# The order of the projections ahead of the first period of a hybrid decoder layer

## The diff under test

Ahead of the first period, `sq`, `k` and `vs` of group 0 come right behind its `f` and `q`; then group 1's transposes, `v` and `gg` of group 0, and then the projections of group 1, whose `q` stands behind its `k`. Group 1's norms, the gate arithmetic of both groups, and the steps of recurrence, attention and closing of group 0 get other places on the scale.

```diff
     r = inproj_steps(1)
-    other = [(("n1", 1, j), 4.0 + 2.0 * j) for j in range(G)]
-    dense = p["f"] + p["q"] + [(("n1T", 1, j), 0.6) for j in range(G)] + r["q"]
-    t = sum(w for _, w in dense)
-    dense += p["sq"] + p["k"] + p["vs"] + r["sq"] + r["k"] + p["v"] + p["gg"] + r["vs"] + r["v"] + r["f"] + r["gg"]
-    other += spread(gate_steps(0), t - 1.0, t + 17.0)
+    other = [(("n1", 1, j), 13.0 + 2.0 * j) for j in range(G)]
+    dense = p["f"] + p["q"] + p["sq"] + p["k"] + p["vs"] + [(("n1T", 1, j), 0.6) for j in range(G)]
+    dense += p["v"] + p["gg"] + r["sq"] + r["k"] + r["q"] + r["vs"] + r["v"] + r["f"] + r["gg"]
+    other += spread(gate_steps(0), 13.9, 28.0)
     for j in range(G):
-        other += tile_steps(LINEAR, 0, j, t + 20.0 + 8.0 * j, 0.9)
-        other += tile_steps(SOFTMAX, 0, j, t + 10.6 + 9.6 * j, 0.92)
-        other += tile_steps(CLOSING, 0, j, t + 17.0 + 8.2 * j, 0.9)
-    other += spread(gate_steps(1), t + 49.0, t + 58.0)
+        other += tile_steps(LINEAR, 0, j, 29.0 + 9.0 * j)
+        other += tile_steps(SOFTMAX, 0, j, 24.4 + 10.2 * j, 0.92)
+        other += tile_steps(CLOSING, 0, j, 24.5 + 9.5 * j)
+    other += spread(gate_steps(1), 73.0, 79.0)
     order += merge(dense, other)
```

## The program it belongs to

```python
xn = _rmsnorm(h, ln_mix)
zq, zf, zi, zg, sq, sk, sv = _split(xn @ w_in)
o_hg, S_new = _hgrn2(zq, zf, zi, zg, lb, hg_norm, S0)   # q = silu(zq), f = lb+(1-lb)*sigmoid(zf), out * silu(zg)
o_swa = _swa_prompt(q, k, v, sinks)                     # q, k, v are sq, sk, sv by head
h = h + jnp.concatenate([o_hg, o_swa], axis=-1) @ w_out
u = _rmsnorm(h, ln_mlp) @ w_up
h = h + jnp.square(jax.nn.relu(u)) @ w_down
```

## Where the time went without the edit

| | |
|---|---|
| time, median of 3 runs | 1680.08 us (1679.5 to 1771.87) |
| profiled execution | 1679.31 us, span of its slowest core 1678.2 us |
| PE busy | 1538.1 us (92%) |
| DVE busy | 871.0 us (52%) |
| ACT busy | 690.8 us (41%) |
| POOL busy | 156.5 us (9%) |

### Profiler output for the unedited kernel

One profiled execution on the slowest core, in us unless ns is written; L12 is line 12 of the kernel. 1 busy time (PEld: TensorE's weight loads), 2 busy tenths in 40 slices (PEclk: granted clock), 3 DMA queues, 4 the chain that ended last, 5 costly groups with the idle time before them and its releaser, 6 DMA issues.

```text
span 1678.2 us, 28689 instructions; the slowest of 8 cores (1663.9 to 1678.2 us)
## 1 busy us (share of the span) xinstructions
PE 1538.1 (92%) x9301; PEld 759.7 (45%) x9301; DVE 871.0 (52%) x1894; ACT 690.8 (41%) x1258; POOL 156.5 (9%) x200
## 2 busy tenths in 40 slices
PE   4788689998999989999999989999999999888998
PEld 2343344444444444444444444444444454444553
DVE  3366476335762556436662576436662576375223
ACT  4556542544343532535343542535343542513131
POOL 3011111101110001000000001000000011141000
PEclk9798799999999999999999999999999999999999
DMA  9964568789847663347424473347324561986321
GB/s 204 225 149 100 162 140 177 157 213 237 240 133 212 207 220 126 124 166 276 150 101 164 162 276 126 116 174 270 132 102 164 182 239 59 293 254 205 126 101 63
DMA packets 73455, 290.61 MB, mean 173 GB/s; under 512 B 10944, under 2 KB 28352, under 8 KB 50496
## 3 DMA queue, kind: packets, MB, share of 16 engines
q1 hardware_dynamic: 59872, 254.70, 44.0%
q0 software_dynamic: 13440, 34.08, 13.4%
HBM read 276.18 MB, written 48.63 MB: 194 GB/s over the span
## 4 chain that ended last, share of the span: by engine, by line
PE 77%; DMA 6%; DVE 6%; ACT 6%; issue 5%; POOL 0%; DVEq 0%; ACTq 0%; SPq 0%; POOLq 0%
PE pb L608 34%; PE pb L763 26%; PE pb L750 6%; PE pb L616 4%; DMA XR<-x 3%; DMA wr<-wall 1%; ACT s_junk L832 1%; PE pb L629 1%; PE pb L662 1%; DMA wr<-wbf 1%; PE pb L670 1%; ACT s_rl L981 1%; PE pb L640 1%; PE pb L693 1%; DVE XR L1260 1%
## 5 line engine op out<-in xcount | busy, mean ns | idle before, releaser
L608 PE MATMUL pb<-s_hnT,wr 128*128 128x512 bf16 x2176 | 519.6, 388 | 8.1 <-ACT U L876 5.4
L763 PE MATMUL pb<-wr,aT 128*128 128x512 bf16 x2112 | 474.7, 379 | 1.0 <-DMA wr<-wall 0.3
L608 PEld LDWEIGHTS pb<-s_hnT,wr 128*128 128x128 bf16 x2176 | 207.9, 100 | 248.5 <-issue 36.0
L763 PEld LDWEIGHTS pb<-wr,aT 128*128 128x128 bf16 x2112 | 202.7, 98 | 237.0 <-issue 4.6
L981 ACT ACTIVATE s_rl<-pb 128x512 bf16<-128x512 f32 (+1 forms) x288 | 160.5, 560 | 346.7 <-PE pb L608 335.7
L1244 DVE TENSOR_TENSOR aT<-s_rl 128x512 bf16<-128x512 bf16 (+1 forms) x288 | 126.5, 442 | 275.1 <-ACT s_rl L981 274.4
L1253 DVE SCALAR_TENSOR_TENSOR XR<-pb,s_hrs,XR 128x512 f32<-128x512 f32 x132 | 98.9, 750 | 261.2 <-PE pb L763 261.2
L608 PE MATMUL pb<-xnT,wr 128*128 128x512 bf16 (+1 forms) x1024 | 223.2, 366 | 8.3 <-ACT aT L876 2.9
L608 PEld LDWEIGHTS pb<-xnT,wr 128*128 128x128 bf16 x1024 | 96.0, 99 | 118.3 <-issue 16.9
L832 ACT ACTIVATE s_junk<-XR 128x1024 bf16<-128x1024 f32 x99 | 104.2, 1053 | 65.7 <-DVE XR L1253 34.1
L750 PE MATMUL pb<-wr,s_omT 128*128 128x512 bf16 x464 | 104.9, 379 | 3.8 <-POOL s_omT L1404 2.0
(11 more groups left out here) (192 smaller groups left out, 1546.5 us busy)
## 6 DMA issues: line engine op xcount, KB each, us to landing
wr<-wbf SPq DMA_DIRECT2D x155, 1024.0 KB, 6.7
XR<-x SPq DMA_DIRECT2D x64, 512.0 KB, 8.9
wr<-wall POOLq DMA_DIRECT2D x58, 512.0 KB, 12.5
wbf<-wr SPq DMA_DIRECT2D x21, 1024.0 KB, 12.9
y<-XR SPq DMA_DIRECT2D x32, 512.0 KB, 8.3
wr<-wbf SPq DMA_DIRECT2D x7, 512.0 KB, 6.0
sg<-st SPq DMA_DIRECT2D x9, 256.0 KB, 8.2
ss<-sg SPq DMA_DIRECT2D x9, 256.0 KB, 3.1
```

Of the source, the lines that this page charges most:

```text
L608: ins = mm(bk[:, 0:TB], lhsT=W[:, h, k, :], rhs=src[:, k, :], start=k == 0, stop=k == 7)
L763: ins = mm(bk, lhsT=aT(g)[:, fl, j * 128:(j + 1) * 128], rhs=W[:, f, :], start=fl == 0, stop=fl == 15)
```

## Expected

TensorE was taken to bound the whole kernel (92% busy), but not before the first period, where the change acts. 17 + 5 - 2 = 20 us gained gave 1660 us, 8 in 10 between 1645 and 1672.

## Measured

Faster: a run takes 1.1% less time than it did.

Against the kernel before on the same chip, the changed kernel takes 0.9888 of its time, 95% interval 0.9866 to 0.991: 1.1%, or 18.8 us of 1679.8. Its profiled execution took 1659.87 us, where that of the kernel before took 1679.31 us. A second comparison gave 0.989, 0.9872 to 0.9907. Of the first comparison's four runs with the change, two were disturbed (one die at a lower clock), and neither they nor the plain median of all four, 1788 us, enter the ratio.

The account below looks back on a forecast made before the run.

Parts of the forecast that it names:

- The gap of 15 us: Between first projections of group 0 and group 1, TensorE idles 15 of 31 us, caused by ScalarE's norms and table loads.
- Group 0's projections done near 70 us, 17 us ahead of the old order: Ahead of the first period, TensorE finishes group 0's projections near 70 us; the old order reaches equal work near 87.
- The weights: Ahead of the first period, keys land near 44 us, output weights near 80; TensorE waits only a few us.
- The tail, "a little more": 5 us: At the end of the stretch before the first period, the last tile's closing no longer trails the last projection: 5 us gained.
- Table loads, minus 2 us: Group 1's query Silu evictions among attention's exponentials add up to eight table loads, 10 us of ScalarE; perhaps 2 show.
- The later periods: The periods after the stretch that the change acts on were to stay unchanged.

## Review

### Why the prediction was right in time and side, and wrong in how the time is gained

**The main cause.** Attention and recurrence of group 0 run earlier, and the closing of its tiles (output projection, norm, transpose) follows them earlier. In the mean of the eight cores, the first gate step stands on ScalarE at 42.9 us and not at 65.0, the first recurrence step at 68.4 and not at 89.3, attention's last transpose at 145.1 and not at 169.4, and the last output projection at 148.8 and not at 174.7. On the slowest core the last output projection stands at 152.0 us with projections and gates of group 1 behind it, where the old order had it at 176.6 us behind all projections. The parts don't add up one by one: the new order of projections with the old places of gates, attention, recurrence and closing took 1.0007 of the kernel before; the changed kernel with the closing alone put back took 0.9973; the old kernel with the closing alone pulled forward took 1.0024; all together take 0.9888. Whether the new order of projections is needed for it is not shown. The gates and queries of group 0 were projected by 45.2 us in the old order too, and no run kept that order and gave the gates and attention earlier places.

**The time.** 1660 us was forecast, which is 20 us less, and 18.8 us less was measured. The sum was 17 us for projections of group 0 done sooner, 5 us for the earlier closing and 2 us lost to table loads. Without the earlier closing only 4.5 us of gain were left (0.9973), and the new order of projections alone brought none (1.0007). The earlier closing carried 14 us, but only with attention early. So the 5 was too small and the 17 too large and put to the wrong thing; that their sum came within 2 us is luck.

**The gap of 15 us.** TensorE was said to be idle for 15 of the 31.4 us between its first projection and group 1's first. It was busy for 21.05 us there, so idle for 10.3: the matmuls had been costed at the full clock, and the granted clock of that stretch was 0.85. The cause that was named holds. ScalarE did four norms among the evictions with eight table loads, and putting the norms back into that place in the changed kernel cost 11.6 us by the ratios; there the first gate step came 9.9 us later and the recurrence 7.0.

**Group 0's projections done near 70 us, 17 us ahead of the old order.** This is the step that failed. The last one ended at 86.4 + 1.9 = 88.3 us, and the old order had as many projections done at 87.0 us. The gap was filled, and idle time came back behind it: ScalarE had norms, gates and evictions to do together (10.8 us of work between 47 and 60 us), and from 54.7 to 72 us TensorE was busy for 11.4 of 17.3 us at a granted clock of 0.66, where before it had been busy throughout at 0.88. Between 20 and 90 us TensorE was busy for 54.2 us before and 53.8 us after. What was ahead at 88 us was attention and recurrence, by one tile, not the projections: the second tile's recurrence began at 85.5 us, where before the first tile's began at 90.4.

**The weights.** They allowed the order, as forecast. The 256 KB chunks, the keys' among them, took 28.5 us and the output weights' chunks 48.1 us from issue to landing (medians; 30.1 and 58.2 before), and behind the first projection TensorE waited for no weights at all, where a few us had been allowed.

**The tail, "a little more": 5 us.** That the last tile's closing no longer trails the last projection is right, and the size was off. With the closing alone put back the last hnT copy came 11.6 us later and the kernel took 14 us more by the ratios. The addition behind the last output projection then stands on VectorE behind the gates of group 1. In the old kernel the closing alone pulled forward cost 4 us.

**Table loads, minus 2 us.** Up to eight more were feared from group 1's queries among the exponentials. On balance none came: up to the first MLP step the slowest core has 21 table loads in place of 28, and behind 55 us 18 in both kernels. That is the whole difference in ScalarE's instructions, 1251 in place of 1258. From 20 us to the first MLP step it is busy for 89.3 us in place of 103.2.

**The later periods.** Unchanged on the slowest cores, as forecast: 1487.2 and 1487.0 us from the first MLP step to the end. In the mean of the eight cores they took 1481.5 and 1483.5 us.

### What to carry to other kernels

When work is moved into an idle stretch, ask which engine made it idle: if it is the one that must also evict the moved work, the wait can move along with the work, as it did here. What an order of projections is worth is read from the chain that it feeds, and here the first start of that chain and the place of its last step had to move together. Before a last step is pulled forward, look at what it waits for: if that is its own input, an earlier place gives nothing, and here it cost 4 us.

### What the runs showed of the hardware

Half of the time saved ahead of the first MLP step is the same matmuls in less time. From 20 us to that step the kernel before has 752 matmul records and 128.96 us of busy time at a mean granted clock of 0.86, the changed one 747 and 119.44 us at 0.91. Sixteen matmuls of an output projection took 3.62 us in the changed kernel, with TensorE at work in front of them and a granted clock of 1.00, the 2.4 GHz level. In the kernel before, right behind a wait of 4.85 us, they took 6.09 us, and the granted clock was 0.50, the 1.2 GHz level, for the first 2.6 us of them and 0.65 in the mean of the rest. The Trainium skill, "TensorE: Matmul & The Clock Gate", Part 1, says that "the default state is throttled, and activity releases the throttle"; the trace agrees. So this wait for ScalarE cost its own 4.85 us and 2.5 us more in the matmuls behind it.

Table loads, in the tail of the changed kernel (ScalarE's timeline):

```profile
159.25 1.05 ACT L831 ACTIVATE s_junk<-XR 128x1024 bf16<-128x1024 f32 x1
160.20 0.19 ACT L831 ACTIVATION_READ_ACCUMULATOR s_junk<-XR 128x1 f32 x1
160.41 1.28 ACT L906 ACT_TABLE_LOAD   x1
161.71 0.72 ACT L906 ACTIVATE s_Enb<-s_bt,s_lnho 128x512 f32<-128x512 f32 x1
```

From the end of the one function (160.39 us) to the start of the next (161.71 us) the switch takes 1.32 us. The Trainium skill, "ScalarE: Activation LUTs", What ACT_TABLE_LOAD costs, gives about 2.66 us for every switch, a drain among them; the trace shows half of that, and the measurement decides. The Trainium skill, "ScalarE: Activation LUTs", Table sets: the hidden batching unit, has ln and exp together in one set, and here the trace agrees: in the changed kernel's first norm of group 1 the Ln of L843 ends at 43.43 us and the Exp of L845 starts at 43.52, with no load between them.

Between 161.3 and 171.8 us TensorE still waits 10.5 us in the changed kernel, for a copy to hnT that stands on VectorE behind six instructions of group 1's gates (162.5 to 170.8 us). These wait in turn for ScalarE, which loads a table five times between 157.4 and 170.8 us. No run here tried to move the copy.
